# A hybrid decoder layer: RWKV-7 inversion on packed 64x64 diagonal blocks, and products in pairs of even and odd heads

**Trace summary.** One profiled execution on the slowest core, in us unless ns is written; L12 is line 12 of the kernel. 1 busy time (PEld: TensorE's weight loads), 2 busy tenths in 40 slices (PEclk: granted clock), 3 DMA queues, 4 the chain that ended last, 5 costly groups with the idle time before them and its releaser, 6 DMA issues.

```text
span 852.7 us, 9400 instructions
## 1 busy us (share of the span) xinstructions
PE 666.7 (78%) x4006; PEld 420.5 (49%) x4006; DVE 172.3 (20%) x349; ACT 129.1 (15%) x266; POOL 22.4 (3%) x69
## 2 busy tenths in 40 slices
PE   5999999999999999998954765666646647756655
PEld 4888866998888888845411321312213213213111
DVE  1247456324010033415410100100101001001002
ACT  2233042454100102013200000000000000000002
POOL 5400000000000000000000000000000000000000
PEclk9999999999998999999987887886978878878878
DMA  8923423000232515955899999999999999999993
GB/s 262 373 101 129 168 99 128 22 1 2 99 104 94 180 63 201 419 224 198 332 427 429 428 429 428 425 428 430 427 430 429 426 429 430 428 429 430 428 415 158
DMA packets 36539, 244.70 MB, mean 287 GB/s; under 512 B 2542, under 2 KB 3644, under 8 KB 24732
## 3 DMA queue, kind: packets, MB, share of 16 engines
q1 hardware_dynamic: 36044, 243.31, 70.1%
q0 software_dynamic: 464, 0.94, 0.4%
HBM read 243.20 MB, written 1.05 MB: 286 GB/s over the span
## 4 chain that ended last, share of the span: by engine, by line
PE 57%; DMA 35%; SPq 3%; issue 2%; DVE 2%; ACT 0%; ACTq 0%; POOL 0%; DVEq 0%; POOLq 0%
DMA ring<-in_exp_w_dram 35%; PE ps L497 26%; PE ps L892 8%; PE ps L807 3%; PE ps L916 3%; PE ps L657 2%; PE ps L646 2%; PE ps L629 2%; SPq L319 1%; SPq L314 1%; PE ps L613 1%; PE ps L599 1%; PE ps L904 1%; PE ps L873 0%; PE ps L824 0%
## 5 line engine op out<-in xcount | busy, mean ns | idle before, releaser
L892 PE MATMUL ps<-ring,xg 128*32 128x512 f32 x384 | 134.5, 713 | 60.1 <-DMA late_scan<-in_exp_w_dram 60.1
L497 PE MATMUL ps<-hT,ring 128*128 128x256 f32 x800 | 177.9, 384 | 0.1
L892 PE MATMUL ps<-arena,xg 128*32 128x512 f32 x336 | 127.4, 737 | 54.9 <-DMA ring<-in_exp_w_dram 54.9
L497 PEld LDWEIGHTS ps<-hT,ring 128*128 128x128 f32 x800 | 153.9, 193 | 23.0 <-issue 1.3
L892 PEld LDWEIGHTS ps<-ring,xg 128*32 128x32 f32 x384 | 31.1, 129 | 111.7 <-issue 111.7
L892 PEld LDWEIGHTS ps<-arena,xg 128*32 128x32 f32 x336 | 28.7, 133 | 99.9 <-issue 99.9
L916 PE MATMUL ps<-ring,hidT 128*32 128x512 f32 x160 | 62.4, 725 | 19.7 <-DMA late_scan<-in_exp_w_dram 18.8
L916 PE MATMUL ps<-arena,hidT 128*32 128x512 f32 x176 | 62.4, 717 | 17.7 <-DMA ring<-in_exp_w_dram 17.7
L892 PE MATMUL ps<-late_mixer,xg 128*32 128x512 f32 x128 | 69.7, 706 | 0.0
L892 PE MATMUL ps<-late_scan,xg 128*32 128x512 f32 x112 | 64.8, 744 | 0.0
L1601 DVE TENSOR_TENSOR arena<-arena,ps 128x512 f32<-128x512 f32 x8 | 5.5, 687 | 263.2 <-PE ps L892 263.2
(11 more groups left out here) (326 smaller groups left out, 780.8 us busy)
## 6 DMA issues: line engine op xcount, KB each, us to landing
ring<-in_exp_w_dram SPq DMA_DIRECT2D x34, 2048.0 KB, 19.3
arena<-in_exp_w_dram SPq DMA_DIRECT2D x32, 2048.0 KB, 19.2
ring<-in_w_in_dram SPq DMA_DIRECT2D x13, 2048.0 KB, 8.1
late_mixer<-in_exp_w_dram SPq DMA_DIRECT2D x11, 2048.0 KB, 23.9
late_scan<-in_exp_w_dram SPq DMA_DIRECT2D x11, 2048.0 KB, 28.1
ring<-in_w_branch_dram SPq DMA_DIRECT2D x3, 2048.0 KB, 7.8
arena<-in_exp_w_dram SPq DMA_DIRECT2D x12, 512.0 KB, 11.0
ring<-in_w_out_dram SPq DMA_DIRECT2D x2, 2048.0 KB, 7.7
```

The costliest lines, as they stand in the source:

```text
L497: mm = pe.matmul(b[:, i * T:(i + 1) * T], w[:, k, (c0 + i) * P:(c0 + i + 1) * P], rhs[:, k, :], start=(k == 0), stop=(k == nk - 1))
L892: mm = pe.matmul(ps[strip(e), 4 + g, :], xg[b][:, k, strip(e)], w[:, k, :], start=(k == 0), stop=(k == KD - 1))
```

**Timings so far.**

| What | us |
|---|---|
| median of 3 runs | 854.83 |
| the profiled execution: its time | 854.48 |
| its span in the profile | 852.7 |
| TensorE matmul busy, of the span | 666.7 (78%) |
| TensorE weight load busy | 420.5 (49%) |
| VectorE busy | 172.3 (20%) |
| ScalarE busy | 129.1 (15%) |
| GpSimd busy | 22.4 (3%) |

**Computes.**

```python
def step(state, inp):
    r_t, w_t, k_t, v_t, a_t, b_t = inp
    sa = jnp.einsum('bhvk,bhk->bhv', state, a_t)
    state = (state * w_t[:, :, None, :] + sa[..., None] * b_t[:, :, None, :]
             + v_t[..., None] * k_t[:, :, None, :])
    return state, jnp.einsum('bhvk,bhk->bhv', state, r_t)
...
h = rmsnorm(x, norm1_g[l])
z = h @ w_cols
...
proj = jnp.einsum('bsiw,iwd->bsid', ys, w_branch[l])
merged = jnp.sum(gates * proj, axis=2).astype(x.dtype)
x = x + merged @ w_out[l]
h2 = rmsnorm(x, norm2_g[l])
x = x + hier_moe(h2, ...)
```

**Modification.** The inverse is built only for the two 64x64 blocks on the diagonal of each 128x128 block. Both are packed, one on partitions 0 to 63 and one on 64 to 127, so that a tile is 64 columns wide and a product is two instructions in opposite corners of TensorE's array. The transpose is no longer made: the level's second product is done a second time with the operands exchanged, which gives the transposed result, and one masked copy takes both. The corner between the two 64-blocks is computed last (A64, U), and ScalarE and GpSimd assemble the 128x128 transposed inverse `invT` in a place of its own. The first step L uses matmuls against the identity, and stands among the scores. The value products run in pairs of an even and an odd head over four buffers of probabilities. X1, Y0 and Y1 alternate even and odd heads, and the products with the state stand behind all the others.

```diff
-LEVELS = (2, 4, 8, 16, 32, 64)
+LEVELS = (2, 4, 8, 16, 32)
...
-    for t in range(2):
-        plan += [(f"sc{n}", 1) for n in range(8 * t, 8 * t + 8)] + [(f"av{t}", 0)]
-    plan += [(f"L{g}", 1) for g in range(4)] + [(f"G1_{g}", 1) for g in range(4)]
+    for n in range(0, 16, 2):
+        plan += [(f"sc{n}", 1), (f"sc{n + 1}", 1)]
+        plan += [(f"av{n // 8}", 0)] if n % 8 == 6 else []
+        plan += [(f"L{n // 4 - 1}", 1)] if n % 4 == 0 and n else []
+    plan += [("L3", 1)]
     for b in LEVELS:
-        plan += [(f"A{b}_{g}", 1) for g in range(4)]
-        plan += [(f"T{b}_{g}", 1) for g in range(4)]
-        plan += [(f"G{b}_{g}", 1) for g in range(4)]
-    plan += [(f"pt{h}", 0) for h in range(5)] + [("o0", 1)]
-    plan += [(f"pt{h}", 0) for h in range(5, 8)] + [("o1", 1)]
+        plan += [(f"A{b}_{g}", 1) for g in range(4)] + [(f"T{b}_{g}", 1) for g in range(4)]
+    plan += [(f"A64_{g}", 1) for g in range(4)] + [(f"U_{g}", 1) for g in range(4)]
+    plan += [(f"pt{h}", 0) for h in range(6)] + [("o0", 1), ("pt6", 0), ("pt7", 0), ("o1", 1)]
...
-        tri = blk(8, 2).rearrange("p (n t) -> p n t", n=16)
-        triT = blk(10, 2).rearrange("p (n t) -> p n t", n=16)
-        triA = blk(12, 2).rearrange("p (n t) -> p n t", n=16)
+        tri_pair = blk(8, 2).rearrange("p (x n t) -> p x n t", x=2, n=16)
+        tri, triT = tri_pair[:, 0], tri_pair[:, 1]
+        triA = blk(12).rearrange("p (n t) -> p n t", n=16)
+        invT = blk(10, 2).rearrange("p (n t) -> p n t", n=16)
...
-        probT = flat_gm[:, 3072:3072 + 2 * 384].rearrange("p (b k) -> p b k", b=2)
+        probT = [flat_gm[:, 3072:3456], flat_gm[:, 3456:3840], blk(8)[:, 0:384], blk(8)[:, 384:768]]
+        wide_masks = flat_gm[:, 1024:1024 + 12 * P].rearrange("p (x l c) -> p x l c", x=2, l=6)
...
+                for x, first in ((0, b), (1, 0)):
+                    view = wide_masks[:, x, lev, :].rearrange("p (n c) -> p n c", c=2 * b)[:, :, b - first:2 * b - first]
+                    link(nc.gpsimd.memset(view, 1.0))
+                    link(nc.gpsimd.affine_select(out=view, in_=view, compare_op=ALU.is_ge, fill=0.0, base=-first,
+                                                 pattern=[[-2 * b, nb], [0, b]], channel_multiplier=1))
+                    link(nc.gpsimd.affine_select(out=view, in_=view, compare_op=ALU.is_ge, fill=0.0, base=first + b - 1,
+                                                 pattern=[[2 * b, nb], [0, b]], channel_multiplier=-1))
+            for x in range(2):
+                nc.gpsimd.tensor_tensor(level_mask[:, :, x, :], wide_masks[:, x, :, 0:64], wide_masks[:, x, :, 64:P],
+                                        ALU.add).then_inc(s["levels_ok"], 1)
...
+            nc.gpsimd.memset(invT[64:P, :, 0:64], 0.0).then_inc(s["corner_ok"], 1)
...
+            halves = (slice(0, 64), slice(64, P))
+
+            def level_start(g):
+                b = open_fill(f"L{g}")
+                for i in range(4):
+                    n = 4 * g + i
+                    wait_drained(pe, f"sc{n}")
+                    for rows in halves:
+                        mm = pe.matmul(b[rows, i * 64:(i + 1) * 64], sc[rows, n, 0, rows], ident[rows, rows],
+                                       start=True, stop=True)
+                close_fill(f"L{g}", mm)
+
...
-            for g in range(4):
-                b = open_fill(f"L{g}")
-                for i in range(4):
-                    n = 4 * g + i
-                    wait_drained(pe, f"sc{n}")
-                    mm = pe.transpose(b[:, i * P:(i + 1) * P], sc[:, n, 0, :], ident[:])
-                close_fill(f"L{g}", mm)
-
-            def transpose_tri(name, g, source):
-                b = open_fill(name)
-                wait_drained(pe, source)
-                for i in range(4):
-                    mm = pe.transpose(b[:, i * P:(i + 1) * P], tri[:, 4 * g + i, :], ident[:])
-                close_fill(name, mm)
-
-            for g in range(4):
-                transpose_tri(f"G1_{g}", g, f"L{g}")
-
-
-            low = slice(64, P)
+                if n % 4 == 0 and n:
+                    level_start(n // 4 - 1)
+            level_start(3)
+
             for size in LEVELS:
                 for g in range(4):
                     b = open_fill(f"A{size}_{g}")
-                    for i in range(4):
-                        n = 4 * g + i
-                        if size == 64:
-                            mm = pe.matmul(b[low, i * 64:(i + 1) * 64], sc[0:64, n, 0, 64:P], tri[0:64, n, 0:64],
+                    wait_drained(pe, f"L{g}" if size == 2 else f"T{size // 2}_{g}")
+                    for n in range(4 * g, 4 * g + 4):
+                        i = n % 4
+                        for rows in halves:
+                            mm = pe.matmul(b[rows, i * 64:(i + 1) * 64], sc[rows, n, 0, rows], tri[rows, n, :],
                                            start=True, stop=True)
-                        else:
-                            mm = pe.matmul(b[:, i * P:(i + 1) * P], sc[:, n, 0, :], tri[:, n, :], start=True, stop=True)
                     close_fill(f"A{size}_{g}", mm)
                 for g in range(4):
                     b = open_fill(f"T{size}_{g}")
-                    wait_drained(pe, f"G{size // 2}_{g}", f"A{size}_{g}")
-                    for i in range(4):
-                        n = 4 * g + i
-                        if size == 64:
-                            mm = pe.matmul(b[low, i * 64:(i + 1) * 64], triT[low, n, 64:P], triA[low, n, 0:64],
+                    wait_drained(pe, f"A{size}_{g}")
+                    if size == 2:
+                        need("triT_ok", 2 * g + 2)
+                    for n in range(4 * g, 4 * g + 4):
+                        i = n % 4
+                        for rows in halves:
+                            pe.matmul(b[rows, i * 64:(i + 1) * 64], triT[rows, n, :], triA[rows, n, :], start=True, stop=True)
+                        for rows in halves:
+                            mm = pe.matmul(b[rows, 256 + i * 64:256 + (i + 1) * 64], triA[rows, n, :], triT[rows, n, :],
                                            start=True, stop=True)
-                        else:
-                            mm = pe.matmul(b[:, i * P:(i + 1) * P], triT[:, n, :], triA[:, n, :], start=True, stop=True)
                     close_fill(f"T{size}_{g}", mm)
-                for g in range(4):
-                    transpose_tri(f"G{size}_{g}", g, f"T{size}_{g}")
+
+            high, low = halves
+            for g in range(4):
+                b = open_fill(f"A64_{g}")
+                wait_drained(pe, f"T32_{g}")
+                for n in range(4 * g, 4 * g + 4):
+                    i = n % 4
+                    mm = pe.matmul(b[low, i * 64:(i + 1) * 64], sc[high, n, 0, low], tri[high, n, :], start=True, stop=True)
+                close_fill(f"A64_{g}", mm)
+            for g in range(4):
+                b = open_fill(f"U_{g}")
+                wait_drained(pe, f"A64_{g}")
+                for n in range(4 * g, 4 * g + 4):
+                    i = n % 4
+                    mm = pe.matmul(b[high, i * 64:(i + 1) * 64], triA[low, n, :], triT[low, n, :], start=True, stop=True)
+                close_fill(f"U_{g}", mm)
 
...
-            def pv(h):
+            def pv_pair(h):
                 b = bank(f"o{h // 4}")
                 if h % 4 == 0:
                     open_fill(f"o{h // 4}")
-                wait_drained(pe, f"pt{h}")
-                orow = slice(64 * (h % 2), 64 * (h % 2) + 64)
+                wait_drained(pe, f"pt{h}", f"pt{h + 1}")
                 c0 = (h // 2 % 2) * T
-                head = slice(h * DH, (h + 1) * DH)
                 if h == 0:
                     wait_drained(pe, "av0", "av1")
-                pe.matmul(b[orow, c0:c0 + P], va[:, 0, head], probT[:, h % 2, 0:P], start=True, stop=True)
+                both = [(slice(64 * i, 64 * i + 64), slice((h + i) * DH, (h + i + 1) * DH), probT[(h + i) % 4]) for i in range(2)]
+                for rows, head, p in both:
+                    pe.matmul(b[rows, c0:c0 + P], va[:, 0, head], p[:, 0:P], start=True, stop=True)
                 for j in range(2):
-                    mm = pe.matmul(b[orow, c0 + P:c0 + T], va[:, j, head], probT[:, h % 2, (1 + j) * P:(2 + j) * P],
-                                   start=(j == 0), stop=(j == 1))
-                return mm
-
-            pT(0)
-            pT(1)
-            for h in range(H):
-                mm = pv(h)
-                if h % 4 == 3:
+                    for rows, head, p in both:
+                        mm = pe.matmul(b[rows, c0 + P:c0 + T], va[:, j, head], p[:, (1 + j) * P:(2 + j) * P],
+                                       start=(j == 0), stop=(j == 1))
+                if h % 4 == 2:
                     close_fill(f"o{h // 4}", mm)
-                if h + 2 < H:
-                    pT(h + 2)
+
+            for h in range(4):
+                pT(h)
+            pv_pair(0)
+            pT(4)
```

(184 more changed lines are left out.)

**After the run.** Faster: a run takes 3.4% less time than it did.

The changed kernel takes 825.66 us (median of 4 runs, 824.23 to 826.49) against 854.89 us for the kernel before in the same measurement: a ratio of 0.9661, 95% interval 0.9649 to 0.9672, or 29.2 us less.

The account below looks back on a forecast made before the run. TensorE was taken to set the pace until the mixer's last projections, expert weights' DMA from 422 us. Inversion (15 to 19 us) plus values and states (11 to 12) were taken as 27 us saved: 827.5 us, range 819 to 838.

Parts of the forecast that it names:

- two sums: In the mixer on TensorE: 15 to 19 us saved in the inversion, 11 to 12 us in values and states.
- TensorE's gain reaches the end whole: Expert weights' DMA binds from 422 us but starts after TensorE, so savings before 402 us should reach the end whole.
- The inversion: Building the inverse in the mixer: start, five levels and the size-64 level together save 15 to 19 us.
- The start: Between last mask and first A: loses about 3 us, less 1 to 1.5 us that L takes among the scores.
- the last level: Size 64 of the inversion: falls from 5.6 to about 3.7 us, 2 us less.
- the five levels: Inversion levels before size 64: from 8.89 to 5.8 to 6.7 us each, 11 to 15.5 us off in all.
- The case that I gave for a loss: Opposite corners do not overlap: 114 ns a product, 10.9 us a level, kernel at 857 us; chance of slower 0.04.
- VectorE's softmax, the rival: Load experiments: softmax products and late masked copies hold TensorE; holding the load back leaves 825.7 us; no chance given.
- X1 and Y1, forecast at 3.3 and, with Y0, 4.8 us: State steps, sorted by size and paired: X1 from 6.6 to 3.3 us, Y0 and Y1 from 9.3 to 4.5.
- The value products: Attention's products with the values: fall from 10.4 to about 7 us, where ScalarE's copies begin to bind.

**Why the prediction was right, and where its steps missed.**

The prediction was 827.5 us, range 819 to 838; the kernel takes 825.66 us against 854.89 us before. The main cause is that TensorE's serial work in the mixer became shorter, above all in the inversion, where a level fell from 8.89 to 5.60 us, and that everything behind it, the loads of expert weights that bind the last 430 us included, starts as soon as TensorE is done. The trace shows 16.3 us from the inversion, 2.4 us from attention's value products, 3.8 us from X1, 2.2 us from the clock behind X1, and 4.6 us from Y0 and Y1: 29.3 us, and the span is 29.4 us shorter. The forecast's two sums, 15 to 19 and 11 to 12 us, give 26 to 31 us with 28.5 in the middle; the 27 us that it took stand nearer the low end, without a reason. That the total came out so close is in part luck, since gains that were not in the sum made up for a loss that was not in it either.

**That TensorE's gain reaches the end whole: right.** The first gather of the experts starts at 373.09 us in place of 402.38, 29.3 us sooner, and the end keeps that: in all eight profiles the rest, from that gather to the end, takes 448.7 to 450.9 us.

**The inversion, forecast at 15 to 19 us: 16.3 us, but as the sum of misses that cancel.** The start gave 2.7 us in place of 1.5 to 2, the last level 2.1 us in place of 2, and the five levels 11.5 us, inside the forecast 11 to 15.5. Without the pause told below they would have given over 16. I had taken 5.8 to 6.7 us for a level, from 60 to 70 ns a product. An undisturbed level takes 5.60 us, 58 ns a product, against 8.89 us before, because products in opposite corners of the array overlap: with the same products ordered by corner, in runs of four and eight, a level took 8.33 us and the kernel's ratio was 0.978 in place of 0.966. The case that I gave for a loss, 114 ns a product and 10.9 us a level, was too harsh even for that kernel, since products overlap at the borders of runs that short. The other half of the level's gain is the transpose: A and T cost 3.57 us each and the transposes 1.75 before; A costs 1.87 us now, and T with its exchanged second product 3.73 us. The Trainium skill, page "TensorEngine Tiling (Array Packing)", section "Key Properties", says that different tiles can load weights and multiply in parallel; the trace agrees, with 58 ns against 114 ns for 64x64.

**A term was missing: a pause that the shorter products themselves expose.** TensorE stopped for 2.84 us at 147.7 us, and its clock then stood at 1.2 GHz for part of the stretch to 154.65 us; the A of size 4 took 3.19 us in place of 1.81. Together that cost 4.7 us of the inversion's gain. Its cause is a 3 MB load of later weights from 142 to 151 us. With that load held back until the value products were done, the pause and the low clock vanished and TensorE reached the experts 4.6 us sooner (ratio 0.9631, 2 to 3 us of the time); with it moved to the next levels, the pause came at 158.87 us, 2.61 us long. VectorE's softmax, the rival, stayed where it was in both.

TensorE waits there for its own instructions, as far as the records reach. The pause lies in the middle of a group of products, where no semaphore is left to wait for. The DMA queue of instructions brings its next 0.02 MB at 144.6 us without the load and at 148.0 us under it; with the load moved, it brings none for 7 us and then one at 159.1 us. In all four profiles with a pause this transfer takes about 1.1 us, and TensorE goes on 1.2 to 1.5 us after its end. With the products ordered by corner the transfer was late too (146.9 us), but the slower stream, 87 ns a product, did not pause. No record names the waiting instruction itself, nor why the load delays the transfer. The Trainium skill, page "Runtime: NRT & Kernel Launch", section "Instruction fetch mechanics", says that a sequencer refills its instructions in blocks of 16 KiB by a DMA queue of its own, which agrees with those 0.02 MB, and that the fetch is hidden since instructions are issued more slowly than they arrive; under this load that did not hold, and the measurement decides.

**X1 and Y1, forecast at 3.3 and, with Y0, 4.8 us: 3.8 and 4.6 us. Right, but the gain has more than one part.** The forecast set the 0.36 us a product, where the sizes alternate, against 0.11 to 0.22 us elsewhere, and did not separate what sorting by size brings from what pairing heads brings. TensorE does pay for each change between products of 128 rows and of 64 rows. With heads side by side but the sizes not sorted, X1 took 3.63 us in place of 2.77, six changes more at 0.14 us each, and Y1 3.66 in place of 2.77. An estimate from that price: the 14 changes saved make 2.0 us of X1's 3.8 and of Y1's 4.55. Most of the rest of Y1 comes from heads side by side: products of 128 rows take 0.11 us each in place of 0.22, and those of 64 rows 0.13 us. In X1 only the ones of 64 rows gain by that, about 0.7 us, and 1.0 us was the low clock, at which its last four pieces took 0.57 to 0.62 us. Y0 had its heads side by side already and gave 0.06 us. The new order of X1 and Y1 alone, in the kernel before, brought a ratio of 0.9885, 9.8 us of 853.11, of which the clock is a part. On this the Trainium skill, page "TensorEngine Tiling (Array Packing)", section "Key Properties", says that changing the tiling mode drains TensorE; the trace agrees with 0.14 us a change.

**The clock behind X1 was not in the sum.** In the kernel before, the granted clock averaged 0.76 from 254 to 262 us and 0.91 up to 278 us, and the 32 products of the gate took 16.2 us in place of 14.0. I had taken X1's low rate for its own cost and had not asked what it does to the work behind. With only X1 and Y1 reordered in the kernel before, the clock stayed at 2.4 GHz and the gate took 14.01 us; unsorted in the changed kernel, it fell to an average of 0.57 for 3.85 us and the gate took 15.66 us. The old order of X1 brings the low clock, with TensorE busy all the while by its records. What makes it do so stays open: Y1 changed row size as often for 7.3 us in the kernel before, with 341 GB/s beside it from 294 to 300 us, and the clock stayed at 2.4 GHz.

**The value products, forecast to fall from 10.4 to about 7 us: 8.0 us.** ScalarE binds ahead of them, as forecast, but longer: it first builds the diagonal of the inverse (two copies of 1.06 us), then the corner, and TensorE waits 1.6 us for the first probabilities.

**What to carry to other kernels.**

Count TensorE's small float32 products by corner and by row size: neighbours in opposite corners of the array cost half (58 against 114 ns), and each change between 128 and 64 rows costs 0.14 us. Look at the granted clock behind such a stretch too, as two of four here brought it down. When a change makes TensorE run through many more instructions per microsecond, look at which bulk load runs beside it, and start that load later if it is not needed. Read what a shorter stage gives to the clock of its neighbour, not only its own length.

**What the runs showed that I had not expected.**

A bulk load of 3 MB stops TensorE for 1.8 to 2.8 us when its products come every 58 ns (2.84, 2.02, 2.61 and 1.75 us in four profiles), and does not when they come every 87 ns; by the DMA queue its instructions come some 2.5 to 3.4 us late there (an estimate against the kernel whose load was held back). In three of the four the clock fell to 1.2 GHz behind the pause, which cost 1.8 to 1.9 us more; behind the shortest one it stayed at 2.4 GHz. And a stretch in which TensorE is busy all the time by its records, X1 with 0.36 us a product, can still lower the granted clock, to an average of 0.76 from 254 to 262 us, while Y1, which alternates in the same way, did not.
